# A hybrid decoder layer on eight cores: an early selection matrix, a folded norm scale, residual rows first, and a shorter lead of the splits

### Which function is being tuned?

```python
mean = jnp.mean(y, axis=-1, keepdims=True)                 # over the 64 values of a head
var = jnp.mean(jnp.square(y - mean), axis=-1, keepdims=True)
y = (y - mean) * lax.rsqrt(var + LNX_EPS) * lnx_w + lnx_b
y = y + jnp.sum(r * k * r_k, axis=-1, keepdims=True) * v   # "bonus"
y_a = y * g
...
merged = sigmoid(g_a) * (y_a @ w_o_a) + sigmoid(g_b) * (y_b @ w_o_b)
x = x + merged @ w_out
x = x + 0.5 * swiglu_ffn(x, ffn2_norm, ffn2_wg, ffn2_wu, ffn2_wd)
```

### What was edited?

The selection matrix becomes a tile that outlives the stages and is loaded at the start of mixing. The norm's scale and bias are folded in mixing: `bonus` becomes (`bonus` + `lnb`) * `g` and `g` becomes `g` * `lnw`; the last stage then multiplies `y` by `g` behind the mean and adds only `bonus` at the end. The products with the identity that bring the residual rows into the "out" banks come right behind each "merged_t" transposition, ahead of all of the chunk's products. At ("o", 1), ("out", 1) and ("hn_t", 1) the splits are one unit less ahead.

```diff
@@ -2258,7 +2258,7 @@
     return rounds + middle + out[:at] + [("gate_out", FT - 1)] + out[at:]
 
 
-def mix(sems, nc, B, a, o, prefetch, store, spill, place, late):
+def mix(sems, nc, C, B, a, o, prefetch, store, spill, place, late):
 
     with ExitStack() as ctx:
         sem = lambda n: sems("m_" + n)
@@ -2272,11 +2272,22 @@
         fs = FoxSample(ctx, sems, nc, B, M, bank[5:8], a, fp.o_ev)
         gates = Gates(sems, nc, B, a, bank[1], place)
         order = mix_order()
+        folded = sem("folded")
+
+        def fold(dve):
+
+            column = lambda n: C["pars"][:, PCOL[n]:PCOL[n] + FT, None].broadcast_to([P, FT, NAR])
+            nc.vector.tensor_tensor(B["bonus"], B["bonus"], column("lnb"), ALU.add).then_inc(folded, 1)
+            dve.wait_ge(folded, 1)
+            nc.vector.tensor_tensor(B["bonus"], B["bonus"], B["g"], ALU.mult).then_inc(folded, 1)
+            dve.wait_ge(folded, 2)
+            nc.vector.tensor_tensor(B["g"], B["g"], column("lnw"), ALU.mult).then_inc(folded, 1)
         block = ctx.enter_context(nc.Block())
 
         @block.sync
         def _(sp):
             sp.dma_start(rw.s_sample[:], a["state"]).then_inc(rw.s_in, 16)
+            sp.dma_start(B["bsel"], a["bsel"]).then_inc(B["bsel_in"], 16)
             sp.wait_ge(fs.vn_mm, 1)
             store.wait(sp)
             for i in range(gates.SLOTS):
@@ -2348,6 +2359,7 @@
                     fs.dve_max(dve)
                 if step == "fs_normalise":
                     fs.dve_normalise(dve)
+                    fold(dve)
 
         @block.scalar
         def _(act):
@@ -2549,15 +2561,16 @@
                 eng.wait_ge(self.used, i - LOW_DEPTH + 1)
             ops.tensor_tensor(lo, raw, hi.bitcast(F32), ALU.subtract).then_inc(self.low[who], 1)
 
-    def products(self, out, i, piece, hi, lo, start, stop):
+    def products(self, out, i, piece, hi, lo, start, stop, shared=False):
 
         high, low = self.hi[:, i % HIGH_DEPTH, piece], self.lo[:, i % LOW_DEPTH, piece]
-        self.nc.tensor.matmul(out, hi, high, start=start, stop=False)
-        self.nc.tensor.matmul(out, hi, low, start=False, stop=False)
-        return self.nc.tensor.matmul(out, lo, high, start=False, stop=stop)
+        self.nc.tensor.matmul(out, hi, high, start=start, stop=False, skip_group_check=shared)
+        self.nc.tensor.matmul(out, hi, low, start=False, stop=False, skip_group_check=shared)
+        return self.nc.tensor.matmul(out, lo, high, start=False, stop=stop, skip_group_check=shared)
 
 
 INSIDE = {("mean", 0): -2, ("var", 0): 1, ("hn_t", 0): 2, ("hn_t", 1): 1}
+SOONER = {("o", 1): 1, ("out", 1): 1, ("hn_t", 1): 1}
 
 
 def finish_steps():
@@ -2600,7 +2613,7 @@
         acc = [ctx.enter_context(nc.psum_tensor(f"e_acc{i}", [P, 512], F32))[:] for i in range(2)]
         stream.add_slots(ctx, "stream_raw", STREAM_DEPTH - stream.in_mixing)
         stream.split_buffers(ctx, place)
-        bsel, ident = sb("bsel", [P, P]), B["ident"]
+        bsel, ident = B["bsel"], B["ident"]
         y, yb, x, par, gain = B["y"], B["yb"], B["x_own"], C["par"], C["gain"]("n3")
         split = lambda n, k: (sb(n + "_hi", [P, k, NAR], F32R), sb(n + "_lo", [P, k, NAR], F32R))
         y_s, yb_s, merged_s, hn_s, hid_s = split("y", FT), split("yb", FT), split("merged", DK), split("hn", DK), split("hid", FF)
@@ -2610,7 +2623,7 @@
         x1, junk = sb("x1", [NAR, 2, 512]), sb("junk", [NAR, 512])
         sums, rstd, scaled = sb("sums", [NAR, 3]), sb("rstd", [NAR, 1]), sb("scaled", [P, 2, FT, NAR])
         gate, hid, out = sb("gate", [NAR, 2, 256]), sb("hid", [NAR, 2, 256]), sb("out", [NAR, 2, 512])
-        sel_in, v_link, turned = sem("sel_in"), sem("v_link"), sem("turned")
+        v_link, turned = sem("v_link"), sem("turned")
         freed = [sem(f"freed{s}") for s in range(BANKS)]
         squared, rooted, y_done, yb_high, yb_done = sem("squared"), sem("rooted"), sem("y_done"), sem("yb_high"), sem("yb_done")
         y_high, merges, merged_high, merged_split = sem("y_high"), sem("merges"), sem("merged_high"), sem("merged_split")
@@ -2646,7 +2659,7 @@
 
             at = 0
             for name, n, units in steps:
-                upto = (units[-1] + 1 if units else at_of[name, n]) + LOW_DEPTH - 1
+                upto = (units[-1] + 1 if units else at_of[name, n]) + LOW_DEPTH - 1 - SOONER.get((name, n), 0)
                 while at < min(upto, stream.n):
                     split_units(at)
                     at += 1
@@ -2658,7 +2671,6 @@
 
         @block.sync
         def _(sp):
-            sp.dma_start(bsel[:], a["bsel"]).then_inc(sel_in, 16)
             for i, src in loads[stream.in_mixing:]:
                 stream.load(sp, i, src)
             for n in range(2):
@@ -2678,15 +2690,13 @@
 
                     done(dve, name, n)
                     read(nc.vector.scalar_tensor_tensor(y, spread(psum(name, n), FT), -1.0 / DH, y, ALU.mult, ALU.add), name, n)
+                    dve.wait_ge(squared, 1)
+                    link(nc.vector.tensor_tensor(y, y, B["g"], ALU.mult))
                 if name == "var":
                     dve.wait_ge(rooted, 1)
                     link(nc.vector.reciprocal(root[:], root[:]))
                     link(nc.vector.tensor_tensor(y, y, root[:], ALU.mult))
-                    for f in range(FT):
-                        last = nc.vector.tensor_scalar(y[:, f], y[:, f], par("lnw", f), par("lnb", f), ALU.mult, ALU.add)
-                    link(last)
                     link(nc.vector.tensor_tensor(y, y, B["bonus"], ALU.add))
-                    link(nc.vector.tensor_tensor(y, y, B["g"], ALU.mult))
                     link(nc.vector.tensor_copy(y_s[0][:], y))
                     nc.vector.tensor_tensor(y_s[1][:], y, y_s[0][:].bitcast(F32), ALU.subtract).then_inc(y_done, 1)
                 if name == "o":
@@ -2795,18 +2805,19 @@
                 pe.wait_ge(squared, 1)
                 nc.tensor.matmul(dst[:, 0:FT * NAR], bsel[:], flat(sq[:]), start=True, stop=True).then_inc(turned, 1)
 
-            def chunk(out, units, hi_lo, first=None):
+            def chunk(out, units, hi_lo, first=None, begun=False):
 
                 for j, i in enumerate(units):
                     stream.wait_low(pe, i)
                     for piece in range(2):
                         k = 2 * j + piece
-                        mm = stream.products(out[0:NAR], i, piece, hi_lo[0][:, k], hi_lo[1][:, k], k == 0, k == 2 * len(units) - 1)
+                        mm = stream.products(out[0:NAR], i, piece, hi_lo[0][:, k], hi_lo[1][:, k], k == 0 and not begun, k == 2 * len(units) - 1, begun)
                         if first is not None:
                             first(k)
                     mm.then_inc(stream.used, 1)
 
-            pe.wait_ge(sel_in, 16)
+            pe.wait_ge(B["bsel_in"], 16)
+            rows = []
             for name, n, units in steps:
                 if name == "mean":
                     nc.tensor.matmul(claim(name, n)[:, 0:FT * NAR], bsel[:], flat(y), start=True, stop=True).then_inc(turned, 1)
@@ -2815,19 +2826,20 @@
                     chunk(claim(name, n), units, y_s if n < 2 else yb_s, (lambda k: variance() if k == 2 * INSIDE["var", 0] - 1 else None) if n == 2 else None)
                 if name == "merged_t":
                     turn(name, n)
+                    rows.append(claim("out", n))
+                    for k in range(FT):
+                        nc.tensor.matmul(rows[n][0:NAR, k * P:k * P + P], x[:, FT * n + k], ident[:], start=k == 0, stop=False, skip_group_check=True)
                 if name == "out":
-                    dst = claim(name, n)
+                    dst = rows[n]
 
                     def between(k):
 
-                        if k < FT:
-                            nc.tensor.matmul(dst[0:NAR, k * P:k * P + P], x[:, FT * n + k], ident[:], start=False, stop=False)
                         if n == 1 and k == 2 * INSIDE["hn_t", 0] - 1:
                             turn("hn_t", 0)
                         if k == FT - 1:
                             was_read(pe, "merged_t", 1)
                     was_read(pe, "merged_t", 0)
-                    chunk(dst, units, merged_s, between)
+                    chunk(dst, units, merged_s, between, True)
                 if name == "up":
                     if n == 0:
                         pe.wait_ge(hn_split, 1)
@@ -2892,7 +2904,8 @@
                 front(sems, nc, ring, wide, C, x, total, a, o, B, loaded, dead, place, store)
 
         B["gates"] = gate_places(nc, B, place)
-        late = (nc.sbuf_usable_end - STREAM_LATE * 4096) // 32 * 32
+        late = (nc.sbuf_usable_end - P * 4 - STREAM_LATE * 4096) // 32 * 32
+        B.update(bsel=nc.alloc_sbuf_tensor_at("bsel_kept", [P, P], F32, offset=late + STREAM_LATE * 4096)[:], bsel_in=kept("t_bsel_in"))
         stream = Stream(kept, nc, x_at + FT * TOK * 4, place, late, B["past"])
         plan = finish_plan(stream, a)
```

(2 more changed lines are left out.)

### What does the profiler show before the change?

The page is one execution under the profiler, slowest core; times in us unless marked ns, Lnnn a source line. Parts: engine busy times, 40 slices in busy tenths (PEclk is TensorE's granted clock), DMA queues, the critical chain, the costliest instruction groups (busy, mean ns, idle before and its releaser), DMA issues. The chain is left out here.

```text
span 867.8 us, 15254 instructions; the slowest of 8 cores (854.3 to 867.8 us)
## 1 busy us (share of the span) xinstructions
PE 797.6 (92%) x6276; PEld 689.0 (79%) x6276; DVE 564.8 (65%) x875; ACT 409.7 (47%) x616; POOL 65.6 (8%) x65
## 2 busy tenths in 40 slices
PE   0899999999999999999999997999878985879997
PEld 0899999999999999999899995776237763546664
DVE  4979844699537996655575763345933425879896
ACT  4555432455334554453359513547143205378774
POOL 0300012100021001001000002000320030000000
PEclk9999999999999999999999996688985776799999
DMA  8233342223333324330333302003970456979990
GB/s 253 89 98 98 97 123 86 86 98 88 115 114 98 98 86 119 122 123 25 113 106 126 99 8 75 1 1 113 287 257 25 149 163 192 343 213 320 342 319 14
DMA packets 35133, 114.62 MB, mean 132 GB/s; under 512 B 6232, under 2 KB 7128, under 8 KB 35064
## 3 DMA queue, kind: packets, MB, share of 16 engines
q1 hardware_dynamic: 32328, 105.15, 38.2%
q0 software_dynamic: 2592, 8.46, 3.3%
q10 hardware_dynamic: 144, 0.04, 0.0%
HBM read 112.75 MB, written 0.87 MB: 131 GB/s over the span
## 5 line engine op out<-in xcount | busy, mean ns | idle before, releaser
L454 PE MATMUL ring_f<-f_nh,h_hi 128*128 128x260 f32 x612 | 178.1, 291 | 8.4 <-DVE f_nl L307 6.4
L455 PE MATMUL ring_f<-f_nl,h_hi 128*128 128x260 f32 x612 | 173.8, 284 | 0.0
L456 PE MATMUL ring_f<-f_nh,h_lo 128*128 128x260 f32 x612 | 173.5, 284 | 0.0
L454 PEld LDWEIGHTS ring_f<-f_nh,h_hi 128*128 128x128 f32 x612 | 116.1, 190 | 10.3 <-issue 8.5
L455 PEld LDWEIGHTS ring_f<-f_nl,h_hi 128*128 128x128 f32 x612 | 115.9, 189 | 0.6
L456 PEld LDWEIGHTS ring_f<-f_nh,h_lo 128*128 128x128 f32 x612 | 116.1, 190 | 0.0
L417 DVE TENSOR_TENSOR h_lo<-wide_raw,h_hi 128x1024 fp32r<-128x1024 f32 (+1 forms) x48 | 58.4, 1229 | 82.2 <-ACT h_hi L409 82.1
L454 PE MATMUL ring_f<-f_hh,h_hi 128*128 128x260 f32 x352 | 99.5, 283 | 0.0
L456 PE MATMUL ring_f<-f_hh,h_lo 128*128 128x260 f32 x352 | 99.4, 283 | 0.0
L455 PE MATMUL ring_f<-f_hl,h_hi 128*128 128x260 f32 x352 | 99.3, 282 | 0.0
L456 PEld LDWEIGHTS ring_f<-f_hh,h_lo 128*128 128x128 f32 x352 | 66.4, 189 | 0.0
(11 more groups left out here) (430 smaller groups left out, 1704.0 us busy)
## 6 DMA issues: line engine op xcount, KB each, us to landing
wide_raw<-in_up SPq DMA_DIRECT2D x44, 512.0 KB, 3.5
wide_raw<-in_w_in SPq DMA_DIRECT2D x27, 512.0 KB, 4.3
stream_raw<-in_up SPq DMA_DIRECT2D x21, 512.0 KB, 10.2
g_raw<-in_w_gate SPq DMA_DIRECT2D x16, 512.0 KB, 6.1
wide_raw<-in_down SPq DMA_DIRECT2D x16, 448.0 KB, 3.3
stream_raw_gated<-in_up SPq DMA_DIRECT2D x9, 512.0 KB, 10.2
wide_raw<-in_down SPq DMA_DIRECT2D x8, 512.0 KB, 3.5
stream_raw_gated<-in_down SPq DMA_DIRECT2D x7, 512.0 KB, 12.6
```

The costliest lines, as they stand in the source:

```text
L454: self.nc.tensor.matmul(out, wh, hi, start=start, stop=False, skip_group_check=shared)
L455: self.nc.tensor.matmul(out, wh, lo, start=False, stop=False, skip_group_check=shared)
L456: return self.nc.tensor.matmul(out, wl, hi, start=False, stop=stop, skip_group_check=shared)
```

### What were the times without the change?

| | us |
|---|---|
| median of 3 runs | 868.22 (865.68 to 872.72) |
| profiled execution, its own time | 869.58 |
| its span, slowest core (core 2) | 867.8 |
| spans of the eight cores | 854.3 to 867.8 |
| mean granted TensorE clock, core 2 | 0.931 |

### Faster or slower?

The kernel now needs 0.9% less time.

| | before | after |
|---|---|---|
| median | 868.54 us (865.68 to 872.72, 8 runs) | 860.31 us (859.01 to 863.09, 8 runs) |
| ratio, 95% interval | | 0.991 (0.9887 to 0.9932) |
| profiled execution, its own time | 869.58 us | 862.54 us |
| its span, slowest core | 867.8 us (core 2) | 860.8 us (core 0) |
| mean granted clock of the eight cores | 0.938 | 0.945 |

The kernel became 8.2 us faster, 0.9%. In some executions the cores of one die have a lower granted clock and the time is longer; they are left out of the times and ratios here. In each kernel the slowest core is another one, so the stage is best compared from its own start. The table gives, as the mean of the eight cores, the time from the first VectorE instruction of the last stage (the cast to `e_yb_hi`) to six marks of VectorE's timeline.

What follows compares the result with a forecast made beforehand. The last stage's head is bound by a chain of short VectorE and ScalarE steps, with TensorE full behind it. 2.35 + 1.46 + 1.2 + 0.8 - 0.3 = 5.5 us, 868.2 to 862.7; predicted 862.6 us, range 858.8 to 866.8.

Steps and rivals of the forecast that it cites:

- The early matrix: Last stage's head: TensorE no longer waits 6.5 us for the selection matrix, VectorE's mean step starts at 724.34, not 726.69: 2.35 us.
- The folding: Last stage's head: scaling by norm weight goes, 1.00 us, and one multiply, about 0.46 us; gate multiply falls into a wait.
- The folding's cost in mixing: Mixing: three added multiplies of about 0.46 us on VectorE, which often waits there: 0.3 us loss expected.
- The shorter lead at the last "out" read and at "hn_t": One split less ahead frees about 1.2 us before the last "out" read; at the second "hn_t" nothing more.
- The shorter lead at the last "o" read: Same split goes at the last "o" chunk, but TensorE's products then end about when VectorE is free: 0.8 us.
- The residual rows: First set falls into the 2.5 us wait for merged, second delays the first "out" chunk by as much: zero.
- The clock: Granted 0.66 at 750 to 755 us, after the wait for merged; a shorter wait may keep 2.4 GHz: 1.5 us more.

### Why the time fell by more than the sum said

The forecast was 862.6 us, from 868.2 before, with 858.8 to 866.8 as range and "within 1%" as likeliest; measured were 860.31 against 868.54 us, 8.2 us or 0.9% less. The forecast's parts came to 5.5 us.

**The main cause.** In the head of the last stage TensorE waits for a chain of short VectorE and ScalarE steps: mean, root, scaled `y`, the "o" products, the merge of the two branches, the first and the second copy of the "out" products to `x1`, and the split of the normalised rows (`hn_lo`), with which the FFN can start. This chain became shorter, and TensorE behind it is full, so it reached the end. From the stage's first VectorE instruction to the end of the second `hn_lo` the mean of eight cores fell from 49.99 to 43.27 us, and the whole stage from 142.68 to 136.33 us. Step by step the 6.72 us of the chain are:

| part of the change | forecast, us | measured, us |
|---|---|---|
| selection matrix loaded early | 2.35 | 1.71 |
| norm scale and bias folded | 1.46 | 1.53 |
| shorter lead at the last "o" read | 0.8 | 1.07 |
| merge to first copy: residual rows first | 0, and 1.5 if the clock stays up | 1.27 |
| shorter lead at the last "out" read | 1.2 | 1.14 |

Undone one at a time, in the changed kernel, the parts cost at the second `hn_lo`: the early matrix 1.45 us, the folding 1.34, rows first 2.52, the shorter lead 2.73. They add up to 8.0 and not to 6.7 because rows and lead help each other between merge and first copy: both are needed to keep TensorE's clock up on nearly all cores (31 of 32 with both, 0 of 8 with the shorter lead but the rows inside the chunk, 3 and 4 of 8 in two kernels with rows first and the old lead), and the rows' own time in the chunk is saved only where the shorter lead makes the chunk wait.

**The early matrix, forecast 2.35 us: right in mechanism, too large by 0.64.** The mean step moved from 4.65 to 2.21 us into the stage on core 2, from which the forecast was read (2.44). Over eight cores the root's start moved by 1.71, and with the load alone put back by 1.52, since not all cores wait as long for the matrix: before, the root started 8.8 to 9.1 us in on four cores and 10.2 to 10.5 on core 2 and three others. Why they differ is open. One core's row overstates the price of a load for the program.

**The folding, forecast 1.46 us: right.** `y_lo` ends 1.53 us later with the folding alone taken away. The new multiply by the gate did fall into the wait for ScalarE.

**The folding's cost in mixing, forecast 0.3 us: nothing is seen of it.** The addition and the two multiplies hold the next VectorE step back by 1.36 us (667.93 to 669.29 on core 2). But VectorE's next copy that waits for TensorE starts 5.17 us behind the softmax's reciprocal, just ahead of the folding, on all 24 cores of three kernels without folding and on 37 of 40 with it (4.87 on the other three): the delay ends in a wait.

**The shorter lead at the last "out" read and at "hn_t" (the transposition of the second half), forecast 1.2 us and nothing: right.** It gave 1.14 from copy to copy, and from the second copy to `hn_lo` it takes 5.50 us in every kernel.

**The shorter lead at the last "o" read, forecast 0.8 us: 1.07.** The forecast was low, since VectorE and not TensorE ended last at that read, on seven cores of eight. With the old lead put back, the merge came 1.08 us later. The forecast left out that the split moved from there lands ahead of `merged_lo`, the low part of the merged rows, for which the first "out" chunk waits: at equal clock the changed kernel takes 7.38 us from merge to first copy, with the old lead 7.04. So 0.34 us is given back.

**The residual rows, forecast nothing on balance: this step failed.** The forecast was that the first set of products with the identity hides in TensorE's wait for the merge, and that the second set delays the first "out" chunk by as much as leaves it. With the lead of before that is so: with rows first as the only change it took 7.04 us from merge to first copy, against 7.11 before, at equal clock. But with the shorter lead the chunk waits for `merged_lo` and starts 1.6 us after the merge with or without the second set ahead of it, so the rows' own time in the chunk, 0.88 us, is saved. Two parts of the change that share a wait were priced apart. At equal clock they gave nothing together (7.11 us before, 7.38 after): what this stretch gained, 8.79 to 7.52 us in the mean, is the clock.

**The clock, left open in the forecast with 1.5 us to gain: it came.** In the stretch from merge to first copy it was 1.00 on one core of eight before and on seven after. Core 2 went from 0.80 to 1.00 and the stretch from 8.71 to 7.38 us. That the filled wait does it, together with the shorter lead, was shown by bringing the rows in twice, early as filling and again inside the chunk: eight matmul records more, all cores at 1.00 and 8.26 us, where with the rows inside the chunk only all cores were at 0.68 to 0.83 and it took 10.09. Rows in the wait aren't enough if much of it stays idle: with the old lead put back five cores of eight had 0.80, all of them behind 2.17 us or more of waiting, where the changed kernel waits 0.54 to 1.21 us. TensorE's matmuls come 0.43 us apart at the lower level (1.2 GHz) and 0.23 us apart at the higher (2.4 GHz), both in one chunk. The Trainium skill, TensorE: Matmul & The Clock Gate, Part 1, says that "the default state is throttled, and activity releases the throttle"; the trace agrees: 0.43 us apart comes in just behind the waits, and 0.23 us is back later in the same chunk, with TensorE busy all through it. Some is given back later: TensorE waits 2.9 us for `hn_lo` in both kernels (core 2), and in the 15 us behind it the clock is 0.80 to 0.89 on five cores of eight, before on four, and the rest of the stage took 93.06 us instead of 92.69 in the mean, 93.5 instead of 91.8 on core 2.

**What stays open.** The last stage gives 6.35 us and the median fell by 8.23. The mean span of all cores over all runs fell from 860.3 us (24 runs) to 853.3 (8 runs), that is 7.0, close to the stage's gain. Less the profiled length of the last stage, that leaves 717.6 us ahead of it before and 717.0 after, and 716.7 to 718.0 in the other kernels, so no effect on the earlier stages is seen. The rest is in how far the slowest core lies from the mean, 7.7 us before and 5.8 after; in the other kernels it was 6 to 7.5. No run tells whether this is of the change. The profiled executions start the last stage 2.3 us apart (716.4 and 714.1), but at the softmax's reciprocal, ahead of the folding, they are 3.0 us apart already (666.5 and 663.5), and the other profiles start it anywhere from 714.3 to 715.7. That the forecast came as near as 2.3 us is in part luck: the matrix was priced 0.64 us too high, the clock wasn't in the sum, and the 1.9 us by which the median fell more than the stage have no known cause.

### What carries over to other kernels?

In a head where TensorE waits for short vector steps, price each part at the mark behind it and then ask what shares its wait: a step moved out of one gap can fill or open the next. Matmuls that are needed anyhow and have their inputs early belong into TensorE's waits ahead of a dense stretch; here, with the shorter lead, they gave their own 0.9 us and some 1.8 us more in clock, while at equal clock and with the old lead they gave nothing. Measure such things from the stage's own start on every core, since the kernel's time adds the spread of everything before.

### What did the runs show of the hardware?

With the rows inside the chunk the clock fell after waits of 1.94 and 1.02 us with only four transpositions between them (core 2), and all eight cores had it low from merge to first copy, at 0.68 to 0.83. One wait of 1.21 us with four products with the identity on either side (each four take 1.04 us) left it at 1.00 on all eight cores with the rows brought in twice, and on seven of eight in the changed kernel. Over all eight kernels TensorE's wait ahead of the second transposition and the granted clock from merge to first copy go together: where the wait was 0.53 to 1.35 us, 35 cores of 36 had 1.00, and where it was 1.81 to 3.23 us, 4 of 28. The four that kept it with waits of 2.19 to 2.35 us show that cores which run the same instructions differ. More work made the stretch shorter: 45 matmul records in 8.26 us, 37 in 9.82 us on core 2.
